# Hand-over at the norms: the last three weight slabs tile by tile, row factors during the last token tile, a fourth weight pair, and a new first-stage order

## The edit

The first two token tiles are turned (`first_turns`) before the last token tile of the projection's final group, the third after it, then two feature tiles begin, then the fourth token tile is turned and a third feature tile begins. The final group of a second half is three slabs instead of two; it starts once all its slabs are split. On ScalarE and VectorE the per-row work of one token tile (`rows`) is followed through to the next norm's factor before the next tile's. A fourth pair of split weights lies in the arena; only the slabs named by `extra` may take it, and each split slab takes the pair that was used longest ago. A slab of an output projection that takes the fourth pair waits until all of the first half is done. In the first stage the factors come ahead of the rotary angles on VectorE, and the sine and cosine tables later on ScalarE.

The core of the diff:

```diff
...
+        PAIRS.append(nc.alloc_sbuf_tensor_at("weights_hi_lo3", [P, 2, SLAB], F32R, offset=arena_at + 4 * 13312))
...
+        def extra(name):
+            kind = name[1]
+            return kind in ("gate", "up", "down", "gates") or kind == "out" and name[2] == 1 and name[3] > 0 or name == ("L1", "forget")
+        arrived, pair_slot, pair_before = [], [], []
+        users = {slot: None for slot in range(PAIR_SLOTS + 1)}
+        for i, (name, kt, width, split, pieces) in enumerate(plan):
             earlier = arrived[i - RAW_SLOTS] if i >= RAW_SLOTS else 0
             arrived.append(earlier + 16 * len(pieces))
-            pair_use.append(len(split_slabs) if split else None)
+            slot = before = None
             if split:
-                split_slabs.append(i)
+                slot = min((slot for slot in users if slot < PAIR_SLOTS or extra(name)), key=lambda slot: -1 if users[slot] is None else users[slot])
+                before, users[slot] = users[slot], i
+            pair_slot.append(slot)
+            pair_before.append(before)
...
+                def token_tiles(name, width, source, kt, ready=None, tail=1, ahead=None):
                     outs = [None] * NT
                     step = SLAB // width
                     starts = list(range(0, kt, step))
                     for group in [[k0] for k0 in starts[:-tail]] + [starts[-tail:]]:
                         slabs = [slab((*name, k0)) for k0 in group]
                         for t in range(NT):
+                            if ahead is not None and t == NT - 1 and group[-1] == starts[-1]:
+                                ahead()
...
+                def turn(s, t):
+                    for k0 in (0, 4):
+                        out_ap = bank((s, "turn", t, k0))
+                        pe.wait_ge(dve.done, dve[s, "diag", t])
+                        for k in range(4):
+                            last = e.matmul(out_ap[:, k * P:(k + 1) * P], X[:, t, (k0 + k) * P:(k0 + k + 1) * P], DIAG[:, t, :],
+                                            start=True, stop=True)
+                        last.then_inc(done, tick((s, "turn", t, k0)))
+                def first_turns(s):
+                    for t in range(NT - 2):
+                        turn(s, t)
                 def turn_norm(s, begin):
 
-                    for t in range(NT):
-                        for k0 in (0, 4):
-                            out_ap = bank((s, "turn", t, k0))
-                            pe.wait_ge(dve.done, dve[s, "diag", t])
-                            for k in range(4):
-                                last = e.matmul(out_ap[:, k * P:(k + 1) * P], X[:, t, (k0 + k) * P:(k0 + k + 1) * P], DIAG[:, t, :],
-                                                start=True, stop=True)
-                            last.then_inc(done, tick((s, "turn", t, k0)))
+                    turn(s, NT - 2)
                     pe.wait_ge(dve.done, dve[s, "lo", 1, 0])
                     pe.wait_ge(pool.done, pool[s, "lo", 1, 4])
-                    for name in begin:
+                    for name in begin[:2]:
                         begin_tile(name, HT)
+                    turn(s, NT - 1)
+                    begin_tile(begin[2], HT)
...
+                def last_slabs(after, half):
+                    if after is None or half == 0:
+                        return 1 + half, None
+                    return TAIL, lambda: first_turns(after)
+                def feed_forward(s, after=None):
                     for c in range(NCHUNK):
                         for f in range(NFC * c, NFC * (c + 1)):
                             feature_tile((s, "gate", f * P), HT)
                             feature_tile((s, "up", f * P), HT)
                         for half in range(2):
                             token_tiles((s, "down", c, half), 512, HIDDEN, NFC,
-                                        lambda k, t: pe.wait_ge(dve.done, dve[s, "hidden", NFC * c + k]), 1 + half)
-                pe.wait_ge(consts_in, 32)
-                pe.wait_ge(vectors_in, VECTORS_BY_POOL)
-                pe.wait_ge(vectors_by_scalar_in, VECTORS_BY_SCALAR)
-                e.transpose(bank("columns")[:, 0:NVEC], ROWS[0:NVEC, :], CST[0:NVEC, 0:NVEC]).then_inc(done, tick("columns"))
-                e.transpose(bank("positions")[:, 0:64], PER[0:64, :], CST[0:64, 0:64]).then_inc(done, tick("positions"))
-                turn_norm("L0 attn", [("L0", "forget"), ("L0", "qk", C_QA)])
+                                        lambda k, t: pe.wait_ge(dve.done, dve[s, "hidden", NFC * c + k]), *last_slabs(after if c == NCHUNK - 1 else None, half))
...
+                first_turns("L0 attn")
+                vectors()
+                turn_norm("L0 attn", [("L0", "forget"), ("L0", "qk", C_QA), ("L0", "qk", C_KA)])
...
-                        token_tiles((s, "out", half), 512, MIXED, ND, mixed, 1 + half)
-                    turn_norm(f"{s} ffn", [(s, "gate", 0), (s, "up", 0)])
-                    feed_forward(s)
+                        token_tiles((s, "out", half), 512, MIXED, ND, mixed, *last_slabs(f"{s} ffn", half))
+                    turn_norm(f"{s} ffn", [(s, "gate", 0), (s, "up", 0), (s, "gate", P)])
+                    feed_forward(s, NORMS[2 * layer + 2])
...
+                def turned_norm(s, gain, first, rows):
+                    if rows is None:
+                        for t in range(NT):
+                            scaled_turn(s, gain, t)
+                            low_turn(s, t)
+                            if 0 < t < NT - 1:
+                                splits(SLAB_AT[first] + 1 + t)
+                        return
                     for t in range(NT):
-                        if late and t == 1:
-                            diag(s, NT - 1)
-                        for k0 in (0, 4):
-                            tmp4 = turn_slot((s, t, k0))
-                            bank = full((s, "turn", t, k0))
-                            e.tensor_tensor(tmp4, bank[:, :].rearrange("p (k n) -> p k n", k=4),
-                                            VC[:, gain + k0:gain + k0 + 4].unsqueeze(2).to_broadcast([P, 4, P]), ALU.mult
-                                            ).then_inc(done, tick((s, "scaled", t, k0)))
-                            banks.leave(dve, (s, "turn", t, k0))
-                        tmp4 = turns[s, t, 0].rearrange("p (k n) -> p k n", k=4)
-                        dve.wait_ge(act.done, act[s, "hi", t, 0])
-                        e.tensor_tensor(HT[:, 1, 0:4, t * P:(t + 1) * P], tmp4,
-                                        HT[:, 0, 0:4, t * P:(t + 1) * P].bitcast(F32), ALU.subtract
-                                        ).then_inc(done, tick((s, "lo", t, 0)))
-                        turns.leave(dve, (s, t, 0))
-                        if t == 1:
+                        rows(t)
+                        if t == NT - 2:
+                            scaled_turn(s, gain, 0)
+                            low_turn(s, 0)
+                        if t < NT - 1:
+                            diag(s, t)
+                        if t == NT - 2:
+                            scaled_turn(s, gain, 1)
+                            low_turn(s, 1)
                             splits(SLAB_AT[first] + 2)
+                    scaled_turn(s, gain, 2)
+                    diag(s, NT - 1)
+                    low_turn(s, 2)
                     splits(SLAB_AT[first] + 3)
+                    scaled_turn(s, gain, 3)
+                    low_turn(s, 3)
...
+                    if tail == TAIL:
+                        splits(SLAB_AT[(*name, starts[-1])] + 2)
...
+                for t in range(NT - 1):
+                    diag("L0 attn", t)
+                e.tensor_copy(VC[:, :], full("columns")[:, 0:NVEC]).then_inc(done, tick("columns"))
+                banks.leave(dve, "columns")
+                e.tensor_copy(PEC[:, :], full("positions")[:, 0:64]).then_inc(done, tick("positions"))
+                banks.leave(dve, "positions")
+                for l in range(LAYERS):
+                    c = VEC["diff_sub"] + l
+                    settle()
+                    e.tensor_scalar(VC[:, c:c + 1], VC[:, c:c + 1], 1.0 - lam_init[l], None, ALU.mult).then_inc(done, tick("vectors"))
+                e.tensor_scalar(NBM[:, :], VC[:, VEC["b_merge"]:VEC["b_merge"] + ND], -1.0, None, ALU.mult).then_inc(done, tick("neg bias"))
+                diag("L0 attn", NT - 1)
+                settle()
+                turned_norm("L0 attn", VEC["attn_pre"], ("L0", "forget"), None)
                 ang, whole = arena(8704, T), arena(9216, T)
...
+                    splits_for((s, "qk", C_KA))
...
+                    slabs_of((s, "out", 0), ND, 512, 1)
+                    for t in range(NT):
+                        weigh_rows(s, 0, t, False)
+                    slabs_of((s, "out", 1), ND, 512, TAIL)
+                    def rows(t):
+                        weigh_rows(s, 1, t, False)
```

(244 more changed lines are left out.)

## The computation

```python
for l in range(DEPTH):
    h = rms_norm(x, attn_pre_g[l])
    proj = h @ w_in[l]
    ...
    x = x + rms_norm(mixed @ w_out[l], attn_post_g[l])
    h = rms_norm(x, ffn_pre_g[l])
    y = (jax.nn.silu(h @ w_gate[l]) * (h @ w_up[l])) @ w_down[l]
    x = x + rms_norm(y, ffn_post_g[l])
...
u = rms_norm_2(h, g_norm_mix[l])
...
h = h + mixed @ w_out[l]
f = rms_norm_2(h, g_norm_ffn[l])
h = h + (jax.nn.silu(f @ w_gate[l]) * (f @ w_up[l])) @ w_down[l]
return rms_norm_2(h, g_final)
```

## Baseline

| | us |
|---|---|
| median of 3 runs (lowest to highest) | 2221.07 (2215.41 to 2222.21) |
| profiled execution, its own time | 2219.82 |
| its span in the trace | 2218.5 |
| TensorE matmul busy (share of span) | 2115.0 (95%) |
| VectorE busy | 983.0 (44%) |
| ScalarE busy | 814.4 (37%) |
| GpSimd busy | 229.4 (10%) |

### Its profile

How to read it: one execution, slowest core, us unless ns; L and a number is a source line. 1 busy time by engine, 2 the same in 40 slices (tenths; PEclk the granted TensorE clock), 3 DMA queues, 4 the chain that set the end, 5 groups by cost and what they waited for, 6 DMA issues and landing times. The chain is left out here.

```text
span 2218.5 us, 25479 instructions
## 1 busy us (share of the span) xinstructions
PE 2115.0 (95%) x10364; PEld 1703.0 (77%) x10364; DVE 983.0 (44%) x1809; ACT 814.4 (37%) x1550; POOL 229.4 (10%) x263
## 2 busy tenths in 40 slices
PE   6999999999998999999999998999899999999997
PEld 5767688888887767688888887878665788888886
DVE  6365453323336464453333336645456444323333
ACT  4255452222224255452222324353265324222222
POOL 2003410000000004210000000000165101000000
PEclk9999999999999999999999999999899999999999
DMA  4432323333332312223333232322511233323331
GB/s 144 108 62 78 86 85 97 98 93 103 95 95 67 95 48 77 67 86 95 98 94 100 91 94 67 95 58 76 114 42 32 72 114 87 101 93 100 95 95 66
DMA packets 273833, 192.10 MB, mean 87 GB/s; under 512 B 22172, under 2 KB 241476, under 8 KB 273716
## 3 DMA queue, kind: packets, MB, share of 16 engines
q1 hardware_dynamic: 268704, 177.76, 27.7%
q0 software_dynamic: 4864, 12.67, 2.4%
q10 hardware_dynamic: 148, 0.04, 0.0%
HBM read 186.21 MB, written 4.23 MB: 86 GB/s over the span
## 5 line engine op out<-in xcount | busy, mean ns | idle before, releaser
L613 PE MATMUL bank<-h_features,weights_hi_lo 128*128 128x512 f32 (+1 forms) x5160 | 1131.6, 380 | 9.6 <-POOL h_features L1929 7.7
L613 PEld LDWEIGHTS bank<-h_features,weights_hi_lo 128*128 128x128 f32 x5160 | 929.3, 189 | 195.7 <-issue 14.8
L951 DVE TENSOR_TENSOR weights_hi_lo<-weights,weights_hi_lo 128x1024 fp32r<-128x1024 f32 (+1 forms) x337 | 400.6, 1192 | 684.9 <-ACT weights_hi_lo L1551 684.4
L1551 ACT ACTIVATE weights_hi_lo<-weights 128x1024 fp32r<-128x1024 f32 (+1 forms) x337 | 341.0, 1016 | 375.5 <-PE bank L655 356.3
L653 PE MATMUL bank<-weights_hi_lo,hidden 128*128 128x512 f32 x528 | 205.7, 390 | 0.0
L654 PE MATMUL bank<-weights_hi_lo,hidden 128*128 128x512 f32 x528 | 205.7, 390 | 0.0
L655 PE MATMUL bank<-weights_hi_lo,hidden 128*128 128x512 f32 x528 | 205.6, 389 | 0.0
L1664 ACT ACTIVATE hidden<-arena 128x512 fp32r<-128x512 f32 x66 | 41.7, 632 | 300.1 <-DVE arena L1099 300.1
L1957 POOL TENSOR_SCALAR arena<-arena,row_stats 128x256 f32<-128x256 f32 (+5 forms) x140 | 127.1, 919 | 164.6 <-DVE row_stats L1028 60.8
L1929 POOL TENSOR_TENSOR h_features<-arena,h_features 128x512 fp32r<-128x512 f32 x24 | 30.7, 1279 | 989.6 <-ACT h_features L1579 989.6
L1099 DVE TENSOR_TENSOR arena<-bank,arena 128x512 f32<-128x512 f32 x66 | 45.6, 692 | 181.3 <-PE bank L613 181.3
(11 more groups left out here) (335 smaller groups left out, 2054.4 us busy)
## 6 DMA issues: line engine op xcount, KB each, us to landing
weights<-in_w_in_dram SPq DMA_DIRECT2D x84, 512.0 KB, 3.9
weights<-in_w_gate_dram SPq DMA_DIRECT2D x66, 512.0 KB, 3.8
weights<-in_w_up_dram SPq DMA_DIRECT2D x66, 512.0 KB, 3.8
weights<-in_w_down_dram SPq DMA_DIRECT2D x60, 512.0 KB, 3.6
weights<-in_w_out_dram SPq DMA_DIRECT2D x24, 512.0 KB, 3.7
bias_rows<-decay_scratch POOLq DMA_DIRECT2D x16, 256.0 KB, 4.5
weights<-in_w_cmp_dram SPq DMA_DIRECT2D x16, 256.0 KB, 4.3
weights<-in_w_down_dram SPq DMA_DIRECT2D x12, 256.0 KB, 2.6
```

The source lines that it names most:

```text
L613: last = e.matmul(out_ap, l, r, start=(j == 0), stop=(j == len(pairs) - 1))
L951: e.tensor_tensor(pair_view(i, 1), raw_view(i), pair_view(i, 0).bitcast(F32), ALU.subtract).then_inc(done, tick(("split", i)))
L1551: e.activation(pair_view(i, 0), raw_view(i), ACT.Copy).then_inc(done, tick(("hi", i)))
```

## Measured

Run time stayed within half a per cent, up by 0.23%.

| | us |
|---|---|
| before, median of 20 runs (lowest to highest) | 2216.47 (2213.03 to 2222.72) |
| after, median of 20 runs (lowest to highest) | 2222.28 (2220.58 to 2226.10) |
| after over before | 1.0023, 95% interval 1.0015 to 1.0032 |
| profiled execution of after, its span | 2220.1 |

The account below looks back on a forecast made before the run. TensorE was taken as busy 95% of the span, so only its idle time at the six norms could be won. The terms -3 - 2.8 + 0.7 gave near -5, so 2215 us, range 2203 to 2224.

Parts of the forecast that it names:

- Output projections: Hand-overs after output projections: new order wins 1.5 to 2.4 us each, three-slab stalls about 2.4 us at all three; net 0.7 lost.
- First stage: Start of kernel: TensorE starts some 10 us sooner, value projection's slabs ready near 47.5 us instead of 50.58; 3 us won.
- Down projections: Hand-overs after two down projections: token rows now in series, yet 7 us idle instead of 8.4 each; 2.8 us won.
- a way to slower: At every hand-over, serial token chains and three-slab starts stall more than is won, some 2 us each: 2229 us; slower 0.10.

## Afterwards

### Why the prediction was wrong in sign

The forecast was a gain of about 5 us, and the kernel lost about 5. The main cause is the order in which weights are split at the three output projections. The second half's second slab has the new fourth pair of buffers and is not split until the whole first half is done. ScalarE works in order, so the row squares and two more slabs wait behind it, and TensorE, which needs all three slabs to start the last group of the projection, stood idle for 2.1, 2.1 and 1.8 us. Behind the waits in both layers the granted clock was half (0.53 and 0.54) for 3.4 us, where it had been full before. With that one wait shortened to the first slab of the first half, and all else as changed, the waits and those stretches of half clock were gone and the kernel took 2214.25 us against 2222.28 us: 8.0 us, more than the 5 us by which the change made it slower. The ratio to the kernel before is then 0.9987 (0.9975 to 0.9999) instead of 1.0023 (1.0015 to 1.0032): a gain of about 3 us, still less than the 5 forecast. That 2222.28 us lies inside the range given, 2203 to 2224, is luck: the range was laid around a gain counted from 2221.07 us, and 20 runs put the kernel before at 2216.47.

Point by point:

- Output projections: forecast were 2.4 us of new wait at each of three places, 7.2 in all, against 1.5 to 2.4 us won at each by the new order, and a net loss of 0.7 us; that leaves some 6.5 us for the win. From the first matmul of the output projection to the first of the down projection the change lost 3.13, 3.04 and 0.80 us, 7.0 in all, and 7.0 against 0.7 is the largest miss of the sum. The mechanism and the waits' length were right (2.1, 2.1, 1.8). Two terms failed. The price of a wait was put at its idle time: with the wait for the fourth pair shortened these stretches took 3.75, 3.93 and 2.08 us less, so 6.0 us of waits had cost 9.8. And the win was put too high: without the waits the stretches were 0.62, 0.89 and 1.28 us shorter than in the kernel before, 2.8 us instead of 6.5. In the first layer TensorE's idle time at this hand-over fell only from 3.6 us to 2.4 with the wait shortened, and a feature tile made in halves (the last point of this list) takes 0.55 us of the difference. The waits of the kernel before, from 300 to 330 us:

```profile
PE bank L667 <- DVE diag_rstd L965: 2.0, 2, 1.8
PE bank L613 <- POOL h_features L1929: 1.6, 2, 1.2
```

- A wait put alone into the kernel before shows the price of a wait by itself: 14.8 us of idle time at three places cost 22.5 us there, with half clock (0.52 to 0.55) behind each.
- The Trainium skill, page "TensorE: Matmul & The Clock Gate", section Terms, puts the penalty of a throttled time at that time multiplied by one minus the clock's share. By that rule 3.4 us at half clock cost an estimated 1.7 us, and the traces agree: in the run with a wait alone, 4.9 us of wait and 3.4 us at half clock made the first layer's stretch 6.58 us longer, and in the changed kernel 2.1 us of wait with 3.4 us at half clock cost 3.75 and 3.93 us.
- First stage: forecast was a value projection at 47.5 us, 3 us won. It came at 50.03, 0.55 us won. The turning did start 11 us sooner (9.10 against 20.11), and the factors ahead of the angles are worth 3 us: with only that order undone the value projection came at 53.00 and the kernel took 2224.82 us, 2.5 us more, though the intervals overlap. What the prediction left out is what the rest of the change does in this stage. TensorE now waits 5.54 us between the turning and the first feature tiles, for two slabs' splits, and the clock was 0.52 from 20.5 to 27.3 us: 48 matmuls took 7.85 us there and 5.99 at full clock. A second wait, 1.83 us, was followed by 0.54 from 47.8 to 51.2 us.
- Down projections: forecast were 7 us of idle time instead of 8.4 in each of two places, 2.8 us won. Behind the first layer's it was 6.0 (3.5 for factors, 1.4 for low parts, 1.1 for weights), behind the second's 7.7 (5.2, 1.4 and 1.1), so the serial rows were sized about right. But little of it arrived. In the first layer the time from the start of the last down projection to the next value projection fell by 0.4 us, from 95.31 to 94.90: one turning of 16 matmuls took 3.67 us instead of 2.05 behind a wait of 2.54, at a clock of 0.53. In the second layer the time from the start of the last down projection to the third block's value projection fell by 1.64 us, from 128.50 to 126.86; then that projection waited 1.9 us for weights, a wait that the kernel before does not have, and by its end the change had lost 0.7 us (151.47 against 150.76; 150.80 in the run with a wait alone, which has the old order here). What delayed these weights was not tested.
- Not in the sum at all: the third feature tile at each norm is made in two halves. Forty-eight matmuls of 256 columns take 5.99 us, the 24 of 512 columns that do the same work 5.44 (one slab's period before): 0.55 us more, 3.3 us over six norms, which the stretches above contain. The rows of the two kernels by form show it; before, then after:

```profile
L613 PE MATMUL bank<-h_features,weights_hi_lo 128*128 128x512 f32 x4584 | 1060.7, 392 | 1.4 <-DVE weights_hi_lo L951 1.2
...
L613 PE MATMUL bank<-h_features,weights_hi_lo 128*128 128x256 f32 x576 | 71.9, 285 | 8.2 <-POOL h_features L1929 7.7 <-DVE weights_hi_lo L951 0.5
```

```profile
L627 PE MATMUL bank<-h_features,weights_hi_lo 128*128 128x512 f32 x4440 | 1026.0, 391 | 0.1
...
L627 PE MATMUL bank<-h_features,weights_hi_lo 128*128 128x256 f32 x864 | 109.8, 287 | 14.3 <-DVE weights_hi_lo L987 8.5 <-POOL h_features L2016 5.8
```

The two forms together are busy 1132.6 us before and 1135.8 after. That is counted from rows; no run took the halves back by themselves, and as they also fill a wait for the fourth token tile, what they cost in the end stays open.

By these stretches of one execution of each kernel the change lost some 6.8 us (7.0 and 0.7 lost, 0.55 and 0.4 won), near the 5 to 6 us measured over 20 runs.

The prediction named a way to slower, serial rows and three-slab starts that stall more than is won, some 2 us at each norm. It came true in its second half: the three-slab starts are what made the kernel slower. The serial rows did not: the idle time behind the down projections fell.

### What to carry to other kernels

When a resource is added to a rotation, look at what its first user waits for and at all that stands behind that user on an engine that works in order: here one guard, later than needed, held two more weight slabs and cost 8 us. Price a new wait inside dense matmuls as its idle time and, behind it, half of whatever time the trace shows at half clock; here waits of 14.8 us, with some 17 us at half clock behind them, took 22.5 us. Price the win as carefully: of 6.5 us put down for an earlier start, 2.8 came. And count what an early start adds in instructions: work begun in halves to fill a gap cost 10% more TensorE time (5.99 against 5.44 us a tile).

### What was not expected of the hardware

A wait of 2.1 us amid dense matmuls was followed by 3.4 us at half clock in both layers, and again in both with the first stage's order undone; one of 1.8 us in the third block was not. Waits of 4.9 us were followed by half clock in three places of three, once for some 3.4 us and twice for twice that. Length alone did not decide it: a wait of 2.5 us in the changed kernel's turning was followed by half clock (0.53) behind the first layer's down projection and by none behind the second's. In the kernel before, four waits of 1.6 to 1.8 us, one after another, at each of these two places left the clock at full.
